# Nine of forty gate blocks moved into the last chunks of the Mamba mixer

**Trace summary.** One profiled execution on the slowest core, in us unless ns is written; L12 is line 12 of the kernel. 1 busy time (PEld: TensorE's weight loads), 2 busy tenths in 40 slices (PEclk: granted clock), 3 DMA queues, 4 the chain that ended last, 5 costly groups with the idle time before them and its releaser, 6 DMA issues.

```text
span 1273.1 us, 23035 instructions; the slowest of 8 cores (1263.4 to 1273.1 us)
## 1 busy us (share of the span) xinstructions
PE 1159.4 (91%) x7292; PEld 572.7 (45%) x7292; DVE 653.1 (51%) x1134; ACT 471.5 (37%) x870; POOL 438.7 (34%) x620
## 2 busy tenths in 40 slices
PE   0799988999998668999999899899999999999985
PEld 0455545455554344444444444344444444444432
DVE  1467663688889862334343454434342534333456
ACT  2576554577777442122122253121112121111143
POOL 3303802155555623234222222242324242333342
PEclk9999997999999778999999899999999999999997
DMA  9892111122322718485633631550304030403024
GB/s 191 188 203 46 39 50 30 34 36 44 44 35 44 101 23 126 98 147 113 139 109 107 149 104 54 107 94 13 67 1 67 1 67 1 67 11 57 1 117 157
DMA packets 103868, 98.13 MB, mean 77 GB/s; under 512 B 26991, under 2 KB 85871, under 8 KB 103720
## 3 DMA queue, kind: packets, MB, share of 16 engines
q0 software_dynamic: 54480, 38.31, 22.0%
q1 hardware_dynamic: 49272, 58.36, 15.3%
HBM read 111.93 MB, written 24.63 MB: 107 GB/s over the span
## 4 chain that ended last, share of the span: by engine, by line
PE 54%; DMA 3%; issue 2%; DVE 2%; ACT 1%; POOL 0%; DVEq 0%; SPq 0%; POOLq 0%; ACTq 0%
PE bank L2073 18%; PE bank L2095 17%; PE bank L2055 4%; PE bank L2006 4%; PE bank L2014 4%; PE bank L2018 4%; DMA arena<-sssm 2%; PE bank L2010 2%; DVE arena L2238 1%; DMA arena<-xin 1%; PE bank L2027 1%; ACT arena L2160 1%; PE bank L2041 0%; DVE arena L2184 0%; ACT arena L2135 0%
## 5 line engine op out<-in xcount | busy, mean ns | idle before, releaser
L2238 DVE TENSOR_TENSOR arena<-arena,bank 128x512 f32<-128x512 f32 (+1 forms) x272 | 185.5, 687 | 272.4 <-PE bank L2095 269.3
L2073 PE MATMUL bank<-arena 128*128 128x512 bf16 (+1 forms) x1280 | 237.2, 342 | 12.6 <-ACT arena L2135 10.0
L2095 PE MATMUL bank<-arena 128*128 128x512 bf16 (+1 forms) x1088 | 245.1, 383 | 2.4 <-DVE arena L2238 2.4
L2271 POOL TENSOR_TENSOR arena<-arena 128x512 bf16<-128x512 bf16 (+1 forms) x160 | 141.6, 889 | 270.1 <-ACT arena L2135 269.9
L2135 ACT ACTIVATE arena<-bank 128x512 bf16<-128x512 f32 (+1 forms) x160 | 83.2, 522 | 330.2 <-PE bank L2073 323.6
L2073 PEld LDWEIGHTS bank<-arena 128*128 128x128 bf16 x1280 | 108.7, 98 | 137.0 <-issue 18.3
L2095 PEld LDWEIGHTS bank<-arena 128*128 128x128 bf16 (+1 forms) x1088 | 107.2, 99 | 132.1 <-issue 10.8
L1210 PE MATMUL bank<-arena 128*128 128x512 bf16 x384 | 94.0, 390 | 1.2 <-PEq L406 1.2
L2286 POOL TENSOR_TENSOR arena<-arena 128x512 bf16<-128x512 f32 (+1 forms) x40 | 42.9, 1077 | 146.4 <-DVE arena L2175 123.5
L2055 PE MATMUL bank<-arena 128*128 128x512 bf16 (+1 forms) x272 | 63.7, 390 | 4.9 <-DVE arena L2209 4.2
L2006 PE MATMUL bank<-arena 128*128 128x512 bf16 (+1 forms) x320 | 65.5, 349 | 1.5 <-PEq L1153 1.5
(11 more groups left out here) (224 smaller groups left out, 1678.4 us busy)
## 6 DMA issues: line engine op xcount, KB each, us to landing
arena<-xin SPq DMA_DIRECT2D x32, 512.0 KB, 6.9
arena<-sssm SPq DMA_DIRECT2D x16, 512.0 KB, 5.2
nss<-arena SPq DMA_DIRECT2D x16, 512.0 KB, 3.5
arena<-w_up POOLq DMA_DIRECT2D x8, 1024.0 KB, 8.6
arena<-w_down POOLq DMA_DIRECT2D x8, 1024.0 KB, 13.1
yout<-arena SPq DMA_DIRECT2D x16, 512.0 KB, 2.7
gzd<-arena SPq DMA_DIRECT2D x16, 256.0 KB, 2.2
arena<-sssm POOLq DMA_DIRECT2D x16, 256.0 KB, 4.1
```

Of the source, the lines that this page charges most:

```text
L2073: i = e.matmul(banks[6 + f % 2][:, 0:n], lhsT=wup[p % 2][:, kc, f * 128:(f + 1) * 128], rhs=hT[:, kc, c0:c0 + n], start=(kc == 0), stop=(k ...
L2095: i = e.matmul(banks[down_bank[m]][0:rows, :], lhsT=upT[k % 2][:, f, j0:j0 + rows], rhs=wdn[p % 2][:, f, half * 512:(half + 1) * 512], sta ...
L2238: e.tensor_tensor(out=x1[0:rows, t, hs], in0=x1[0:rows, t, hs], in1=banks[down_bank[m]][0:rows, :], op=ALU.add).then_inc(*x1_add.up(p, t, ...
L2271: e.tensor_tensor(out=upT[k % 2][:, f, 0:n], in0=rl[f % 2][:, 0:n], in1=rl[f % 2][:, 0:n], op=ALU.mult).then_inc(*up_set.up(k, f))
```

**Starting point.**

| quantity | before |
|---|---|
| time, median of 3 runs | 1279.77 us (1278.23 to 1334.71) |
| profiled execution, its own time | 1274.62 us |
| span of its slowest core | 1273.1 us (all cores 1263.4 to 1273.1) |
| PE (TensorE matmul) busy | 1159.4 us, 91% |
| DVE (VectorE) busy | 653.1 us, 51% |
| ACT (ScalarE) busy | 471.5 us, 37% |
| POOL (GpSimd) busy | 438.7 us, 34% |
| mean granted TensorE clock, slowest core | 0.966 of full speed |

**Task.**

```python
h = _rmsnorm(x, norm1)
q, k, v, z, xbc, dt_raw, g_a, g_b = _split(h @ w_in)     # g_a, g_b: 1024 columns each
a_out = _swa_prompt(q, k, v, sinks)                      # 512 wide (sample tokens: _swa_sample)
m_out = _mamba_branch(z, xbc, dt_raw, ...)               # 1024 wide, in chunks of 128 tokens
merged = sigmoid(g_a) * (a_out @ w_oa) + sigmoid(g_b) * (m_out @ w_ob)
x = x + merged @ w_o
hm = _rmsnorm(x, norm2)
x = x + square(relu(hm @ w_up)) @ w_down

# in _ssd, for each chunk: y_diag and y_off of the chunk, then the state passes on
def step(h, inp):
    s_c, d_c = inp
    return h * d_c[..., None, None] + s_c, h
```

**Patch.** Nine blocks with prompt tokens alone (`T` 0 to 2) run in `phase_B`: two in each of the steps 13, 14 and 15 of `chunks`, in pieces between the chunk's own products, the other three in the tail around chunk 16. Their products use the ring of seven banks; their tanh, multiplication and addition stand in the loops of ScalarE, VectorE and GpSimd, with one buffer each for tA, tB, ua and ub (`gate_b`, `part_a`, `side_b` are built as `gate_a`, `part_b`, `side_a` below). `phase_CDE` begins with block 9. Of its 31 blocks, 23 have 512 tokens and 8 have 64; the 16 sample states follow its odd blocks from 9 to 39, before they followed the odd blocks from 5 to 35. To make room, buffers change places: the weights of quarters 0 and 1 lie over `diagW`, `xbcs[0]` and others that the mixer no longer reads, and are loaded from step 11 on. The three row products `rs` now all stand in step 12.

```diff
-        diagD = abf[:, 2 * O_T + 7168:2 * O_T + 8192].rearrange("p (b c) -> p b c", b=8)
-        dt_all = arena[:, O_T + 4096:O_T + 4096 + NTL * 16].rearrange("p (t h) -> p t h", t=NTL)
-        cwh = arena[:, O_T + 4368:O_T + 4416].rearrange("p (b i) -> p b i", b=12)
-        cbh = arena[:, O_T + 4416:O_T + 4432]
-        O_FREE = O_T + 4432
+        O_FREE = O_T + 3584
+        O_END = ARENA_WORDS - 848
+        diagD = abf[:, 2 * O_END:2 * O_END + 1024].rearrange("p (b c) -> p b c", b=8)
+        dt_all = arena[:, O_END + 512:O_END + 512 + NTL * 16].rearrange("p (t h) -> p t h", t=NTL)
+        cwh = arena[:, O_END + 784:O_END + 832].rearrange("p (b i) -> p b i", b=12)
+        cbh = arena[:, O_END + 832:O_END + 848]
...
+        IT = ([(0, 0), (1, 0), (0, 1), (1, 1), (0, 2), (1, 2), (2, 0), (3, 0), (2, 1)]
+              + [(0, 3), (1, 3), (0, 4), (1, 4), (3, 1), (2, 2), (3, 2), (2, 3), (3, 3), (2, 4), (3, 4)]
+              + [(dm, T) for dm in range(4, 8) for T in range(5)])
+        EARLY = 9
...
+            o_xb = [S3.take(3072)]
+            rawb = [S3.bf(516)[:, 0:515] for _ in range(2)]
+            o_xb.append(S3.take(3072))
+            xbcs = [S3.bview(o, 12 * 512).rearrange("p (b t) -> p b t", b=12) for o in o_xb]
+            acs = S3.bview(o_xb[1], NT)
+            scv = S3.fview(o_xb[1] + 1056, 1536)
+            yfm = S3.fview(o_xb[1], 512)
+            hout = S3.fview(o_xb[1] + 512, 1024).rearrange("p (a c) -> p a c", a=8)
+            rawtm = arena[:, O_G + 2112:O_G + 3648]
+            tA = abf[:, 2 * (O_G + 4224):2 * (O_G + 4224) + 512]
+            tB = abf[:, 2 * (O_G + 4480):2 * (O_G + 4480) + 512]
+            ua = arena[:, O_G + 4736:O_G + 5248]
+            ub = arena[:, O_G + 5248:O_G + 5760]
...
-            def chunks(yd, yo, st, sg, xs, cb, mt, ht, so, P, Q, rr, hf):
+            def chunks(yd, yo, st, sg, xs, cb, mt, ht, so, P, Q, rr, hf, gA, pA, gB, pB):
 
                 for s in range(-2, 16):
+                    n = 2 * (s - 13) if s >= 13 else None
                     if s >= 0:
                         yd(s, 1)
                     if s >= -1:
                         Q(*tile(s - 1, 2))
                     if s >= 0:
                         st(s, 0)
+                    if s >= 13:
+                        gA(n)
                     if s >= -1:
                         sg(s + 1, 1)
                     if s >= 0:
                         st(s, 1)
                     if s >= 1:
                         so(s - 1)
+                    if s >= 13:
+                        gB(n)
                     if s >= -1:
                         xs(s + 1)
                     if s >= 0:
                         ht(s)
                     if s >= -1:
                         cb(s + 1)
+                    if s == 12:
+                        rr(0)
+                        rr(1)
+                        rr(2)
+                    if s >= 13:
+                        pA(n)
+                        gA(n + 1)
                     if tile(s, 0):
                         Q(*tile(s, 0))
                     if tile(s, 1):
                         P(*tile(s, 1))
                     if -1 <= s < 15:
-                        yo(s + 1)
+                        yo(s + 1, 0)
+                    if s >= 13:
+                        pA(n + 1)
+                    if -1 <= s < 15:
+                        yo(s + 1, 1)
                     if tile(s, 2):
                         P(*tile(s, 2))
                     if -1 <= s < 15:
                         yd(s + 1, 0)
                     if tile(s, 1):
                         Q(*tile(s, 1))
-                    if 12 <= s < 15:
-                        rr(s - 12)
+                    if s >= 13:
+                        pB(n)
+                        gB(n + 1)
                     if s >= 0:
                         mt(s)
+                    if s >= 13:
+                        pB(n + 1)
                     if tile(s + 1, 0):
                         P(*tile(s + 1, 0))
                 so(15)
+                gA(6)
+                pA(6)
+                gB(6)
+                pB(6)
                 yd(16, 0)
-                yo(16)
+                yo(16, 0)
+                yo(16, 1)
                 yd(16, 1)
                 hf(0)
                 hf(1)
+                gA(7)
+                pA(7)
+                gB(7)
+                pB(7)
                 mt(16)
+                gA(8)
+                pA(8)
+                gB(8)
+                pB(8)
...
+                    def gate_a(n):
+                        dm, T = IT[n]
+                        wait_bank(pe, "gA", n)
+                        pe.wait_ge(wc_in[dm // 2], "ob", dm // 2)
+                        for kc in range(8):
+                            i = e.matmul(bank("gA", n)[:, :], lhsT=wga[dm // 2][:, kc, (dm % 2) * 128:(dm % 2 + 1) * 128],
+                                         rhs=hT[:, kc, T * 512:(T + 1) * 512], start=(kc == 0), stop=(kc == 7))
+                        i.then_inc(*gA_mm.up(n))
...
+                    def part_b(n):
+                        dm, T = IT[n]
+                        wait_bank(pe, "pB", n)
+                        pe.wait_ge(m_kept, 4 * T + 3)
+                        for kc in range(8):
+                            i = e.matmul(bank("pB", n)[:, :], lhsT=wob[dm // 2][:, kc, (dm % 2) * 128:(dm % 2 + 1) * 128],
+                                         rhs=moT[:, kc, T * 512:(T + 1) * 512], start=(kc == 0), stop=(kc == 7))
+                        i.then_inc(*pB_mm.up(n))
...
+                    def side_a(n):
+                        if n >= 1:
+                            dve.wait_ge(merged, n - 1)
+                        if n == 0:
+                            dve.wait_ge(raw_mm, 2)
+                        dve.wait_ge(pA_mm, n)
+                        dve.wait_ge(sig_, "A", n)
+                        e.scalar_tensor_tensor(out=ua, in0=tA, scalar=1.0, in1=bank("pA", n)[:, :], op0=ALU.add, op1=ALU.mult).then_inc(*uv.up("A", n))
...
-                    for s in range(-1, 17):
+                    for s in range(-1, 15):
+                        n = 2 * (s - 13) if s >= 13 else None
                         if tile(s - 1, 2):
                             add_one(*tile(s - 1, 2))
                             conv_out(*tile(s - 1, 2))
-                        if 0 <= s < 16:
+                        if s >= 0:
                             add_state(s, 1)
-                        if s >= 0:
                             scaled(s, 0)
-                        if s < 16:
-                            dt_x(s + 1)
+                        dt_x(s + 1)
                         if s >= 0:
                             scaled(s, 1)
+                        if s >= 13:
+                            side_a(n)
                         if tile(s, 0):
                             add_one(*tile(s, 0))
-                        if s < 16:
-                            weights(s + 1, 0)
+                        weights(s + 1, 0)
                         if tile(s, 0):
                             conv_out(*tile(s, 0))
-                        if s < 16:
-                            carried_part(s + 1, 0)
-                            carried_part(s + 1, 1)
-                            own_part(s + 1, 0)
-                            weights(s + 1, 1)
+                        carried_part(s + 1, 0)
+                        if s >= 13:
+                            side_b(n)
+                        carried_part(s + 1, 1)
+                        own_part(s + 1, 0)
+                        weights(s + 1, 1)
                         if tile(s, 1):
                             add_one(*tile(s, 1))
-                        if s < 16:
-                            gate(s + 1, 0)
-                            own_part(s + 1, 1)
+                        if s >= 13:
+                            side_a(n + 1)
+                        gate(s + 1, 0)
+                        own_part(s + 1, 1)
                         if tile(s, 1):
                             conv_out(*tile(s, 1))
-                        if s < 16:
-                            gate(s + 1, 1)
-                        if s < 15:
-                            add_state(s + 1, 0)
+                        gate(s + 1, 1)
+                        if s >= 13:
+                            side_b(n + 1)
+                        add_state(s + 1, 0)
+                    add_state(15, 1)
+                    scaled(15, 0)
+                    dt_x(16)
+                    scaled(15, 1)
+                    side_a(4)
+                    weights(16, 0)
+                    side_b(4)
+                    weights(16, 1)
+                    side_a(5)
+                    side_b(5)
+                    side_a(6)
+                    side_b(6)
+                    carried_part(16, 0)
+                    carried_part(16, 1)
+                    own_part(16, 0)
+                    gate(16, 0)
+                    own_part(16, 1)
```

(142 more changed lines are left out.)

72 lines of the change are left out of this document (42 added, 30 removed).

**Estimate beforehand.** TensorE was taken to bind the gate stage but not the mixer's end: about 56 us leave, 24 us return, a bound of 32 us (28 us), half lost, about 15 us gained; 1265 us forecast, range 1250 to 1280 us.

**After the run.** Slower: a run takes 1.2% more time than it did.

The changed kernel takes 1292.47 us (median of 4 runs, 1291.86 to 1299.72) where the kernel before takes 1279.0 us (1278.07 to 1334.71) in the same comparison: ratio 1.0121, 95% interval 1.0075 to 1.0166. It is slower by 13 us; 1265 us was forecast. The 1334.71 us is an execution in the chip's slower state, which the ratio leaves out.

The account below looks back on a forecast made before the run.

Parts of the forecast that it names:

- The end of the mixer is not bound by TensorE and has room: From 429 us to the first gate product at 486.3 us, TensorE is busy 36.4 of 57.3 us, at clocks 0.50 to 0.89.
- The mixer's products, 81.5 us in place of a stretch of 57.3 us: Mixer from 429 us: its own products, 27 us at full clock, plus 54.4 us of moved blocks; 24 us more.
- The sum: Mixer end: full-clock product times added up to 81.5 us, 24 us longer, leaving a gain of at most 32 us.
- About 56 us leave the gate stage: Gate stage, bound by TensorE alone: nine blocks take 54.4 us away, and the half-clock first product (3.57 against 1.73 us) goes.
- Of a gain of at most 32 us, half is lost: Mixer and gate stage: in-order pieces, chunk 16's chain, the stage change and the earlier first state leave about 15 us.
- the early first state: Start of the gate stage: the first sample state comes after one gate block and not five; no size of its own.
- A slower end, at about 1295 us: Last mixer chunks: VectorE-TensorE waits outgrow the idle time filled, 10 us for each of three chunks; 0.03 for over 2% slower.

**Why the prediction was wrong.**

The main cause of the measured outcome: the change lets the 16 sample states begin four gate blocks later, behind block 9 and not 5, so the last one comes behind the very last gate block. SyncE has the first loads of x behind that last state. On the slowest core they were issued at 711 us, 7 us behind the projection's first product, where the kernel before issued them at 686 us, 16 us ahead of it. There they meet the 2 MB of MLP weights, and the first takes 16.4 us. TensorE stood still for 21.1 us (4.2 us before), and the stretch from the first projection to the first `w_up` product went from 35.9 to 52.5 us. Putting only the states later, in the kernel before, with no gate block moved, gave 1293.7 us, the same loss. Putting the first two x loads ahead of the last states and the MLP weights behind the second tile's norm, with the nine blocks left where the change has them, gave 1275.7 us.

- **The end of the mixer is not bound by TensorE and has room.** Right. From 429 us to the end of the mixer TensorE had 21 us idle and granted clocks of 0.50 to 0.89; afterwards 51 us in a row are full at 0.99 to 1.00. In that stretch the clock was bought back as supposed.
- **The mixer's products, 81.5 us in place of a stretch of 57.3 us.** The work was sized nearly rightly (82.4 us busy, at a mean granted clock of 0.89) and the waits were not. From 429 us to the first product of the gate stage 100.3 us pass, so 17.9 us are waits: 7.1 us of waiting for `w_ob`, whose load was put one step behind the gate weights, 4.3 us for the output of chunk 16 from VectorE, 3.8 us at the change of stage, and 2.7 us of small waits. With `w_ob` loaded a step earlier the mixer ended 9.3 us earlier and the kernel took 1285.9 us. The sum had the mixer 24 us longer; it was 43 us longer from core 0 before to core 5 after, the slowest core of each, and 47.4 us in the median of the cores.
- **About 56 us leave the gate stage** (nine blocks, and a first product no longer at half clock). It fell by 46.7 us in the median. The half-clock start stayed, since TensorE still idles at the change of stage: the first gate product took 3.57 us again, so 2 us of the 56 were never there to gain. Most of the rest is the sample states: the first one now comes behind the first block of the stage (before, behind the sixth, where the prediction says five), with two short blocks soon behind it. On core 5 the store of state 0 took 11.7 us and the load of state 2 took 14.6 us, and TensorE waited 10.7 us for banks that state updates held; in the median of the cores it waited 6.9 us for such banks, against 2.3 us before. Loading `w_o` behind block 28 shortened the stage by 3 us, no more than executions differ by. What made these transfers slow stays open. The prediction named this term, but had no size for it.
- **Of a gain of at most 32 us, half is lost, because each added piece delays the chunk's next product, and by chunk 16, the change of stage and the early first state.** The first reason was wrong: between the chunks' products nothing was lost. The others came true and were sized too small, and the wait for `w_ob`, which was not foreseen, came on top: the mixer grew by 23 us more than the sum and the gate stage shrank by 9 us less, which is all of the 32 us. By itself that gives a kernel about as fast as before, just within the range that ended at 1280 us.
- **The step that failed:** what comes behind the gate stage was taken as unchanged. The prediction saw the states' shift at its beginning, not at its end. The term left out is +16.6 us, of the 17.7 us between the two profiled executions; it is what carried the time out of the range.
- **A slower end, at about 1295 us, if the added pieces stretch the chain between VectorE and TensorE.** Slower came true, near that number, but by luck and not by that way: TensorE had no idle time in three windows of 17 us in a row there, and VectorE had between 9.3 and 12.9 us of work in each. Nor does the number follow from its working: 10 us for each of three chunks on top of the sum, which stands 28 to 32 us under 1280 us, give 1278 to 1282 us.

The Trainium skill, page "Trainium Kernel Development and Optimization", section "Key Constraints", says that DMAs issued from different engines' queues run on the same 16 DMA engines and interleave. By that rule an x load from SyncE pays for weights that GpSimd issued; the runs agree: the load took 16.4 us beside the weights and 7.3 us once they were moved away, and the gap was 8.7 in place of 21.1 us.

**What to carry to other kernels.**

When work moves out of a stage, look at what is counted off against that work: here the sample states hung on block numbers, and the x loads hung behind the states in one queue's order. Take the issue time of each load that the next stage needs first, and check that it still lies ahead of that stage after the move, and ahead of any bulk load issued at the same border. Compare the traces by stages cut at the first product of each; a gap in code that the diff does not touch shows at once, and one edit of the kernel before can confirm it.

**What the runs showed of the hardware that was not expected.**

- A small load can take several times as long beside bulk weights. The 512 KB load of one x tile lands in 3.4 us by its median in the projection of the changed kernel, but took 16.4 us, 19.8 us and 21.7 us in the three kernels where it was issued within 6 us of the 2 MB of MLP weights; from 710 to 725 us the DMA share is 1.02 to 1.14 in each of the three. With the weights issued later it took 7.3 us. At the start of the gate stage, beside other weights, one state's store took 11.7 us and one state's load 14.6 us, where the medians are 3.7 and 5.9 us.
- A gap costs more than itself, and a short one does too. With the first two x loads alone put ahead, TensorE was idle for 13.8 us and the next 16 projection products took 5.43 us, where 3.45 us is usual; the granted clock was 0.81 from 715 to 720 us and 0.50, its lower level, from 720 to 725 us, while TensorE stood. With the MLP weights later as well, 2.0 us of idle time stood ahead of 16 products that took 5.30 us. The Trainium skill, page "TensorE: Matmul & The Clock Gate", section "What's actually happening", puts it so that the throttled state is the default and activity releases it; this case agrees, with the first gate product behind idle time at 3.57 us for 1.73 us in either kernel.
